# A decoder layer on eight cores: the first stage's rounding, GpSimd's subtractions and three further moves

## The chip, the cores and the metric

One Trainium2 chip, eight cores, one program. Each core makes 256 of the 2048 output rows and reads some rows before its own for keys, values and the convolution. The cores don't talk to each other. The metric is the device time of the slowest core, in microseconds (us); lower is better. PE stands for TensorE, DVE for VectorE, ACT for ScalarE, POOL for GpSimd, SP for SyncE, whose queue issues nearly all DMAs.

## The reference

All tensors are float32; D_MODEL is 1024, the sequence 2048, 12 heads of 64 in three groups with (window, dilation) = (128, 1), (512, 4), (2048, 16).

```python
ada = silu(c) @ w_ada + b_ada;  shift, scale, gate = split(ada, 3)
h = x * (1.0 + scale) + shift
q, k, v, z_attn, u_x, g_b, g_c, z_conv, g_mix_a, g_mix_b = split(h @ w_in + b_in)
o_attn = dilated_window_attention(q, k, v)          # three groups, mixed by their log-sum-exp
y_attn = (o_attn * silu(z_attn)) @ w_proj_attn
conv   = causal_depthwise_conv3(g_c * u_x)
y_conv = (g_b * conv * silu(z_conv)) @ w_proj_conv
merged = sigmoid(g_mix_a) * y_attn + sigmoid(g_mix_b) * y_conv
x = layer_norm(ALPHA * x + gate * (merged @ w_out + b_out))
```

## The kernel before

**Split products.** Products run in a reduced float32 format (fp32r). Each operand is split in two: a high part, which is the value rounded to fp32r, and a low part, which is the value minus its high part. A product is three products: high by high, high by low, low by high (`three`, lines 635 to 644). So every weight tile of 128 x 1024 that lands in `w_raw` is rounded once into `w_hi` (line 997, on ACT, `round_w`) and subtracted once into `w_lo` (line 488). 84 tiles are split so; line 488 runs on DVE for 63 of them and on POOL for 21 (`on_pool`, lines 204 to 213: the tiles of u_x and every fourth of the other projection tiles).

**Order.** `plan()` writes one list of items, `SEQ_PE`, that every engine walks. PE does the items; ACT and DVE drain the accumulators behind it, do softmax and convolution, and after each item round or subtract the tiles that `splits_after` names for it. Each engine takes its instructions strictly in this order.

**First stage** (items "ph", k = 0 to 7, then the "ends"). For each of eight slices of 128 input features four transfers come in: a scale row block and a shift row block of `w_ada` (512 KB each), x transposed (`xr`, 384 KB), and a 128 x 1024 weight slice `ks` (512 KB). DVE reduces the two `w_ada` blocks against silu(c) into scale and shift (line 1230, `scale_of`, `shift_of`). ACT rounds the weight slice (997), makes h in place in `xr` (1040), rounds it into `hr` (1045) and copies the rounded part in another order into `h_hi` (1047). DVE subtracts `w_lo` (488) and `lr` (1204, `h_low`); POOL copies `lr` into `h_lo` (627, `nat_lo`). PE then does three steps of 18 products (690). Four `xr` buffers turn over: SP sends the x of slice k+4 once PE is done with slice k and `nat_lo` is counted (549).

**After it** come the fills q, k, u_x (ux), g_c (gc), g_b (gb), v1, z_conv (zc), z_attn (za), ga, gm, one weight tile each, 24 products. Between them stand "qt" items (894), which start from tiles `kt` and from q rounded by ACT; ACT and DVE drain them (1103, 1372). The far group's scores "S" 0 to 7 (747) multiply `qx` with residue blocks of x, `x3t_in`, two of them at each item, each 512 KB (581): two buffers, so the blocks of S a+1 are sent when S a is done. S 8 to 22 (761) are the pairs of the other two groups. After S, DVE adds the bias and takes the maximum (`bias_max`, 1292, 1296), ACT takes exp (`soften`, 1003), DVE inverts the sum (`invert`, 1300), ACT scales (`normalize`, 1009), PE transposes (T) and weighs values (V). Three accumulator banks turn over: an item waits until the drain of the item three places back has released its bank.

**Last** come "pc" (conv projection), "pa", "out" and the layer norm. DVE's release of bank after pc 1 stands behind a DMA round trip of `gate` and a few wide operations (1458 to 1463).

Of the kernel before, what the change touches and what calls it, by code (L numbers as in the profile page):

```python
# [53 lines left out]
GW3 = D  # L54
I3 = OWN // DIL3
# [148 lines left out]
def on_pool(s):  # L204
    kind, t = TILES[SPLITS[s]][:2]
    if kind == "ks":
        return False
    if kind == "in" and T_UX <= t < T_GB:
        return True
    return kind == "in" and s % 4 == 0  # L210


ON_POOL = [on_pool(s) for s in range(len(SPLITS))]
# [22 lines left out]


def lo_count(s, pool):
    return sum(ON_POOL[x] == pool for x in range(s + 1))

# [39 lines left out]
def build(nc, w_all, w_ada_t, xt_ext, x3_t, x3, x_own, cols_h, consts_h, b_out, ln_g, ln_b, out):  # L280
# [4 lines left out]
    with ExitStack() as top:  # L285
# [123 lines left out]
        x3t_sem = [sem(f"x3t_in{r}") for r in range(2)]  # L409
        x3_sem = [sem(f"x3_in{r}") for r in range(2)]  # L410
        acc_free = [sem(f"acc_free{b}") for b in range(NACC)]
        hi_done = sem("hi_done")
        lo_dve, lo_pool = sem("lo_dve"), sem("lo_pool")
# [71 lines left out]
        def split_lo(eng, tt_op, s, done):
            t = TILES[SPLITS[s]]
            eng.wait_ge(hi_done, s + 1)
            tt_op(raw_tile(t, w_lo), raw_tile(t, w_raw), hi_tile(t).bitcast(F32), ALU.subtract).then_inc(done, 1)  # L488

# [26 lines left out]
        with nc.Block() as block:  # L516
            @block.sync
            def _(sp):
# [22 lines left out]
                for k in range(KT):  # L541
# [3 lines left out]
                    if k == 0:  # L545
                        sp.dma_start(ada_w[0][:, 1], w_ada_t[0, 1]).then_inc(ada_in[1][0], 16)
# [4 lines left out]
                    if k:  # L551
                        sp.dma_start(ada_w[k % ADA_ROOM][:, 1], w_ada_t[k, 1]).then_inc(ada_in[1][k % ADA_ROOM], 16)
# [13 lines left out]
                for frees, _, what, n in sorted(jobs):  # L566
# [13 lines left out]
                    if what == "x3t":  # L580
                        sp.dma_start(x3t_in[:, n % 2], x3_t[n]).then_inc(x3t_sem[n % 2], 16)
# [40 lines left out]
            @block.gpsimd  # L622
            def _(pool):
                nc.gpsimd.memset(kb_rows, 0.0).then_inc(rows_zeroed, 1)
                for k in range(KT):
                    pool.wait_ge(h_lo_done, k + 1)
                    nc.gpsimd.tensor_copy(natural(h_lo[:, k]), late(lr[:, k % X_ROOM], P - PART // DIL2)).then_inc(nat_lo, 1)  # L627
                for n in range(len(SEQ_PE)):
                    for s in splits_after(n):
                        if ON_POOL[s]:  # L630
                            split_lo(pool, nc.gpsimd.tensor_tensor, s, lo_pool)

            @block.tensor
            def _(pe):
# [15 lines left out]
                def features(n, it, cols_of):  # L650
# [5 lines left out]
                    pe.wait_ge(hi_done, split_no(t) + 1)  # L656
# [79 lines left out]
                def scores_of_far(a):  # L736
# [113 lines left out]
                for n, it in enumerate(SEQ_PE):  # L850
# [23 lines left out]
                    if it.kind == "qt":  # L874
# [11 lines left out]
                        pe.wait_ge(hi_done, split_no(t) + 1)  # L886
# [59 lines left out]
                    if it.kind == "pc":  # L946
# [4 lines left out]
                        pe.wait_ge(hi_done, split_no(t) + 1)  # L951
# [29 lines left out]
            def _(act):  # L981
# [49 lines left out]

                for k in range(KT):
                    if k:
                        act.wait_ge(hi_done, 1)
                        round_w(k)
# [4 lines left out]
                    nc.scalar.activation(x, x, ACT.Identity, bias=mod[:, KT + k:KT + k + 1], scale=mod[:, k:k + 1]).then_inc(h_ready, 1)  # L1040
                    act.wait_ge(h_ready, k + 1)
# [151 lines left out]
            def _(dve):  # L1193
# [51 lines left out]
                def h_low(k):  # L1245
                    dve.wait_ge(h_hi_done, k + 1)
# [378 lines left out]
```

## Time and profile before

| | us |
|---|---|
| median of 3 runs | 377.21 (376.09 to 395.12) |
| profiled execution, whole time | 377.58 |
| its span, slowest core (6) | 375.8 |
| spans of the eight cores | 370.4 to 375.8 |
| PE busy on core 6 | 351.8 (94%) |
| DVE, ACT, POOL busy on core 6 | 252.9, 203.9, 62.2 |

What lies around the span is 377.58 - 375.8 = 1.8 us. The line numbers of the rows are those of the kernel before. In a row of the timeline a group of like instructions has its start, how long it ran, and in brackets how long the engine stood idle ahead of it and what released it. PE's busy time is modelled from pipelined products, so gaps between items are read from the idle times in brackets.

### The profile page before, as it was taken

How to read it: one execution, taken by the hardware profiler on the slowest of the kernel's cores; microseconds unless marked ns; L12 is line 12 of the kernel's file. 1: busy time of each engine (PE TensorE's matmuls, PEld its weight loads, DVE VectorE, ACT ScalarE, POOL GpSimd, SP SyncE). 2: the span in 40 equal slices, each digit the busy share in tenths (PEclk: the TensorE clock that was granted, in tenths of full speed). 3: DMA queues.
4: the chain of work that ended last, by engine and by line, in shares of the span. 5: the costliest groups of instructions: out<-in, count | busy, mean ns of one | idle time of the engine just before them, and what ended most of it. 6: DMA issues, size and time to landing. Idle time of an engine off the chain costs nothing.

```text
span 375.8 us, 7333 instructions; the slowest of 8 cores (370.4 to 375.8 us)
## 1 busy us (share of the span) xinstructions
PE 351.8 (94%) x2865; PEld 317.0 (84%) x2865; DVE 252.9 (67%) x447; ACT 203.9 (54%) x353; POOL 62.2 (17%) x34
## 2 busy tenths in 40 slices
PE   7779989999799999999889999999999999999991
PEld 6669879988788778787677779899999999999881
DVE  3877776754953247583858746576999936967867
ACT  2274749868533445554465645958647536442811
POOL 0111114222422022031222200201220220000000
PEclk9989999999999999999989999999999999999997
DMA  6999999956977999895735646355667597754002
GB/s 170 325 328 321 327 302 343 319 201 175 270 228 231 294 318 263 281 289 174 278 118 200 250 143 251 112 173 204 242 205 243 157 303 226 300 205 133 0 0 112
DMA packets 24136, 84.68 MB, mean 225 GB/s; under 512 B 2292, under 2 KB 3236, under 8 KB 23976
## 3 DMA queue, kind: packets, MB, share of 16 engines
q1 hardware_dynamic: 23960, 84.17, 68.9%
q8 instruction: 23, 0.38, 0.4%
q14 instruction: 9, 0.07, 0.1%
q10 hardware_dynamic: 144, 0.07, 0.1%
HBM read 83.15 MB, written 1.08 MB: 224 GB/s over the span
## 4 chain that ended last, share of the span: by engine, by line
PE 75%; DMA 11%; DVE 7%; ACT 2%; issue 2%; SPq 2%; DVEq 0%; ACTq 0%
PE acc L638 16%; PE acc L643 15%; PE acc L640 15%; DMA w_raw<-in_w_all 7%; PE score L747 4%; DMA flow<-in_x_t 4%; PE outp L799 3%; PE score L974 3%; PE acc L690 3%; PE acc L925 2%; DVE xr L1207 2%; PE outp L690 2%; PE score L690 2%; DVE wide L1207 1%; PE acc L912 1%
## 5 line engine op out<-in xcount | busy, mean ns | idle before, releaser
L488 DVE TENSOR_TENSOR w_lo<-w_raw,w_hi 128x1024 fp32r<-128x1024 f32 x63 | 84.6, 1351 | 46.7 <-ACT w_hi L997 46.1
L997 ACT CAST w_hi<-w_raw 128x1024 fp32r<-128x1024 f32 x83 | 85.9, 1047 | 54.7 <-DMA w_raw<-in_w_all 27.3
L488 POOL TENSOR_TENSOR w_lo<-w_raw,w_hi 128x1024 fp32r<-128x1024 f32 x21 | 51.6, 2458 | 190.8 <-ACT w_hi L997 190.8
L638 PE MATMUL acc<-h_hi,w_hi 128*128 128x256 f32 (+2 forms) x432 | 64.7, 292 | 1.9 <-ACTq L1151 1.8
L638 PEld LDWEIGHTS acc<-h_hi,w_hi 128*128 128x128 f32 x432 | 55.7, 190 | 10.0 <-issue 6.6
L643 PE MATMUL acc<-h_hi,w_lo 128*128 128x256 f32 (+2 forms) x432 | 62.2, 287 | 0.0
L640 PE MATMUL acc<-h_lo,w_hi 128*128 128x256 f32 (+2 forms) x432 | 62.0, 287 | 0.0
L643 PEld LDWEIGHTS acc<-h_hi,w_lo 128*128 128x128 f32 x432 | 57.1, 193 | 0.0
L640 PEld LDWEIGHTS acc<-h_lo,w_hi 128*128 128x128 f32 x432 | 56.9, 193 | 0.0
L1003 ACT ACTIVATE prob<-prob,neg_m 128x128 f32<-128x128 f32 (+2 forms) x24 | 10.9, 456 | 39.8 <-DVE neg_m L1296 39.8
L747 PE MATMUL score<-flow,wide 128*64 128x128 f32 x256 | 15.7, 276 | 3.0 <-DMA flow<-in_x_t 3.0
L627 POOL CAST h_lo<-lr 128x384 fp32r<-128x384 f32 x8 | 10.2, 1273 | 50.6 <-DVE lr L1204 50.6
L747 PEld LDWEIGHTS score<-flow,wide 128*64 128x64 f32 x256 | 13.9, 137 | 4.3 <-issue 4.2
L1207 DVE SCALAR_TENSOR_TENSOR xr<-u,cols,xr 128x256 f32<-128x256 f32 x16 | 16.0, 1000 | 0.6
L799 PE MATMUL outp<-flow,prob_t 128*64 128x512 f32 x64 | 15.5, 605 | 0.0
L690 PE MATMUL acc<-cv_hi,w_hi 128*128 128x256 f32 x48 | 9.2, 303 | 6.2 <-ACT cv_hi L1045 6.2
L690 PEld LDWEIGHTS acc<-cv_hi,w_hi 128*128 128x128 f32 x48 | 7.8, 200 | 8.2 <-ACT cv_hi L1045 5.0
L1398 DVE TENSOR_SCALAR wide<-acc,mod 128x128 f32<-128x128 f32 x32 | 10.9, 402 | 3.7 <-PE acc L912 3.6
L1165 ACT ACTIVATE wide<-acc,cols 128x256 f32<-128x256 f32 x16 | 7.5, 471 | 10.6 <-PE acc L643 10.6
L1130 ACT ACTIVATE wide<-acc,mod 128x128 f32<-128x128 f32 x32 | 12.0, 454 | 0.1
L1204 DVE TENSOR_TENSOR lr<-xr,cv_hi 128x768 fp32r<-128x768 f32 (+1 forms) x16 | 11.0, 686 | 0.7 <-ACT cv_hi L1045 0.6
L1207 DVE SCALAR_TENSOR_TENSOR u<-acc,cols,ux 128x258 f32<-128x258 f32 x8 | 3.9, 486 | 10.3 <-PE acc L643 10.2
(211 smaller groups left out, 601.5 us busy)
## 6 DMA issues: line engine op xcount, KB each, us to landing
w_raw<-in_w_all SPq DMA_DIRECT2D x40, 1024.0 KB, 7.1
flow<-in_x_t SPq DMA_DIRECT2D x16, 512.0 KB, 6.3
flow<-in_x SPq DMA_DIRECT2D x16, 512.0 KB, 5.9
wide<-in_w_ada_t SPq DMA_DIRECT2D x12, 512.0 KB, 13.8
flow<-in_w_ada_t SPq DMA_DIRECT2D x8, 512.0 KB, 10.2
w_raw<-in_w_all SPq DMA_DIRECT2D x7, 512.0 KB, 15.1
xr<-in_xt_ext SPq DMA_DIRECT2D x8, 384.0 KB, 12.6
xr<-in_w_ada_t SPq DMA_DIRECT2D x2, 512.0 KB, 4.4
```

The source lines that it names most:

```text
L488: tt_op(raw_tile(t, w_lo), raw_tile(t, w_raw), hi_tile(t).bitcast(F32), ALU.subtract).then_inc(done, 1)
L638: nc.tensor.matmul(to, w[0](k), x[0](k), start=(first and k == 0), stop=False, skip_group_check=True)
L640: nc.tensor.matmul(to, w[0](k), x[1](k), start=False, stop=False, skip_group_check=True)
L643: mm = nc.tensor.matmul(to, w[1](k), x[0](k), start=False, stop=(last and k == n - 1), skip_group_check=True)
L690: return nc.tensor.matmul(to, toks if u.values else w, w if u.values else toks, start=(first_of_bank and k == 0 and step == 0), stop=(k == ...
L747: mm = nc.tensor.matmul(to[r * HEAD:(r + 1) * HEAD, 0:J3], qx[:, k, 2 * a + r], x3t_in[:, r, k], start=(k == 0), stop=(k == KT - 1), skip_ ...
L799: mm = nc.tensor.matmul(outp[r * R3:(r + 1) * R3, half], pt[:, r * R3:(r + 1) * R3], x3_in[:, r, half * 512:(half + 1) * 512], start=True, ...
L974: mm = nc.tensor.matmul(y_ps[piece][:, 0:cols_n], toks, (hi, hi, lo)[step][:, first:first + cols_n], start=(k == 0 and step == 0), stop=(k ...
L997: nc.scalar.copy(hi_tile(t), raw_tile(t, w_raw)).then_inc(hi_done, 1)
L1130: nc.scalar.activation(px_rows(it.a, k), acc[:, BANK_OF[n], k * P:(k + 1) * P], ACT.Identity, scale=mod[:, k:k + 1], bias=mod[:, KT + k:KT ...
L1204: return nc.vector.tensor_tensor(o, a, b, op)
L1207: return nc.vector.scalar_tensor_tensor(out=o, in0=a, scalar=s, in1=b, op0=op0, op1=op1)
```

## The change

- **First stage, weight slices.** DVE rounds the slices 1 to 7 (it did slice 0 before), counted by a new semaphore `ks_hi_done`. DVE's order in a slice is now: round, subtract, `h_low`, scale of k+1, shift of k+1.
- **First stage, h.** ACT writes the rounded h directly from x, and then h itself in place; it no longer rounds h in a second pass. After each slice it copies the low part of the slice before into `h_lo` (`keep_low`), in POOL's stead.
- **DMA order.** The shift block is sent ahead of x.
- **POOL** has no subtraction and no copy left; DVE subtracts all 84 tiles.
- **x blocks.** `x3t_in` has four buffers (`X3T_ROOM`): two in `flow`, one at the end of `xr`, one in `gate_w3`. The blocks of S a are sent after S a-2; those of S 0 and S 1 before the first S.
- **exp of the pairs** (`late_exp`). Where a fill follows S 8 to 22, ACT does exp after it has drained the fill, and DVE inverts after its part of the fill.

```diff
             # SP
+                jobs.append((POS["S", r // 2 - 2, 0] if r >= X3T_ROOM else POS["v2", 2, 0] if r == 2 else -1, 1, "x3t", r))
-                jobs.append((POS["S", r // 2 - 1, 0] if r >= 2 else -1, 1, "x3t", r))
                     sp.dma_start(ada_w[k % ADA_ROOM][:, 0], w_ada_t[k, 0])...
+                    sp.dma_start(ada_w[k % ADA_ROOM][:, 1], w_ada_t[k, 1])...
                     sp.dma_start(xr[:, k % X_ROOM], xt_ext[k])...
-                    if k:
-                        sp.dma_start(ada_w[k % ADA_ROOM][:, 1], w_ada_t[k, 1])...
             # GpSimd
-                for k in range(KT):
-                    pool.wait_ge(h_lo_done, k + 1)
-                    nc.gpsimd.tensor_copy(natural(h_lo[:, k]), late(lr[:, k % X_ROOM], ...)).then_inc(nat_lo, 1)
-                for n in range(len(SEQ_PE)):
-                    for s in splits_after(n):
-                        if ON_POOL[s]:
-                            split_lo(pool, nc.gpsimd.tensor_tensor, s, lo_pool)
             # ScalarE
+                def keep_low(k):
+                    act.wait_ge(h_lo_done, k + 1)
+                    nc.scalar.copy(natural(h_lo[:, k]), late(lr[:, k % X_ROOM], ...)).then_inc(nat_lo, 1)
                 for k in range(KT):
-                    if k:
-                        act.wait_ge(hi_done, 1)
-                        round_w(k)
                     act.wait_ge(x_in[k], 16)
                     act.wait_ge(summed, 2 * k + 2)
-                    nc.scalar.activation(x, x, ACT.Identity, bias=..., scale=...).then_inc(h_ready, 1)
-                    nc.scalar.copy(h, x).then_inc(h_hi_done, 1)
+                    nc.scalar.activation(h, x, ACT.Identity, bias=..., scale=...).then_inc(h_hi_done, 1)
+                    nc.scalar.activation(x, x, ACT.Identity, bias=..., scale=...).then_inc(h_ready, 1)
                     nc.scalar.copy(natural(h_hi[:, k]), late(h[:, 0:LATE], ...)).then_inc(nat_hi, 1)
+                    if k:
+                        keep_low(k - 1)
+                keep_low(KT - 1)
                 for n, it in enumerate(SEQ_PE):
-                    if before and before.kind == "S":
+                    late_exp = before and before.kind == "S" and before.a in PAIRS and it.kind in FILLS
+                    if before and before.kind == "S" and not late_exp:
                         for a in tiles_of(before):
                             soften(a)
...
+                    if late_exp:
+                        for a in tiles_of(before):
+                            soften(a)
                     for s in splits_after(n):
                         round_w(s)
             # VectorE
                 for k in range(KT):
+                    if k:
+                        dve.wait_ge(ks_in[k], 16)
+                        nc.vector.tensor_copy(hi_tile(("ks", k)), raw_tile(("ks", k), w_raw)).then_inc(ks_hi_done, 1)
                     split_w(k)
+                    h_low(k)
                     if k < KT - 1:
                         scale_of(k + 1)
-                    h_low(k)
-                    if k < KT - 1:
                         shift_of(k + 1)
```

Three places in the order of instructions. First DVE, one slice of the first stage (the slice k = 1). Before:

```order
L488 TENSOR_TENSOR w_lo<-w_raw,w_hi 128x1024
L1230 ISA wide,mod<-wide,c_row,b_scale 128x1024
L1230 ISA mod 128x1
L1204 TENSOR_TENSOR lr<-xr,cv_hi 128x768
L1230 ISA wide,mod<-wide,c_row,cols 128x1024
L1230 ISA mod 128x1
```

The same slice on DVE in the changed kernel:

```order
L1256 CAST w_hi<-w_raw 128x1024
L1189 TENSOR_TENSOR w_lo<-w_raw,w_hi 128x1024
L1189 TENSOR_TENSOR lr<-xr,cv_hi 128x768
L1215 ISA wide,mod<-wide,c_row,b_scale 128x1024
L1215 ISA mod 128x1
L1215 ISA wide,mod<-wide,c_row,cols 128x1024
L1215 ISA mod 128x1
```

The rounding has come in at the head, and scale and shift of the next slice both stand behind `h_low` now.

Second ACT around S 10 (the second pair) and the fill ux 5 that follows it. `prob` is the softmax tile, `ux<-acc` the drain of the fill, `wide<-outp` the copy after V 6. Before:

```order
L1124 COPY wide<-outp 128x4x128
L1003 ACTIVATE prob,den<-prob,neg_m 128x256 x2
L1149 ACTIVATE ux<-acc,cols 128x258
L997 CAST w_hi<-w_raw 128x1024
L1009 ACTIVATE prob<-prob,rden 128x256 x2
```

The same place on ACT in the changed kernel:

```order
L1106 COPY wide<-outp 128x4x128
L1131 ACTIVATE ux<-acc,cols 128x258
L981 ACTIVATE prob,den<-prob,neg_m 128x256 x2
L975 CAST w_hi<-w_raw 128x1024
L987 ACTIVATE prob<-prob,rden 128x256 x2
```

The drain has moved ahead of the two exp.

Third SP, from the end of the first stage to S 1. `in_x_t` are the x blocks of S, `in_w_all` pairs of weight tiles, `in_x` the x blocks of V. Before:

```order
L538 DMA w_raw<-in_w_all 128x2x1024
L581 DMA flow<-in_x_t 128x1024 x2
L538 DMA w_raw<-in_w_all 128x2x1024 x2
L583 DMA flow<-in_x 128x1024 x2
L538 DMA w_raw<-in_w_all 128x2x1024 x3
L581 DMA flow<-in_x_t 128x1024 x2
```

The same stretch on SP in the changed kernel:

```order
L524 DMA w_raw<-in_w_all 128x2x1024
L566 DMA flow<-in_x_t 128x1024 x2
L566 DMA gate_w<-in_x_t 128x1024
L524 DMA w_raw<-in_w_all 128x2x1024 x2
L566 DMA xr<-in_x_t 128x1024
L568 DMA flow<-in_x 128x1024 x2
L524 DMA w_raw<-in_w_all 128x2x1024 x3
L566 DMA flow<-in_x_t 128x1024 x2
```

The two blocks of S 1 are sent before S 0; one of them stands ahead of the first weight pair after the first stage.

## Rows read from the trace of the kernel before

**Rows 1.** The page's first part: busy us, share of the span, instructions, per engine.

```profile
PE 351.8 (94%) x2865; PEld 317.0 (84%) x2865; DVE 252.9 (67%) x447; ACT 203.9 (54%) x353; POOL 62.2 (17%) x34
```

**Rows 2.** The cores, one of the eight: span, mean granted TensorE clock.

```profile
core 1: 375.2 us, clock 0.985
```

**Rows 3.** Stretches of core 6: busy time by engine, granted clock, DMA share, GB/s.

```profile
25.00:57.00 32.00, 30.31 (x218) 28.28 (x218) 23.34 (x32) 18.41 (x21) 5.77 (x5) 0.99 1.00 319
...
191.70:196.40 4.70, 4.64 (x26) 4.64 (x27) 1.07 (x5) 3.24 (x7) 2.38 (x1) 0.64 0.36 147
...
270.00:300.00 30.00, 30.00 (x252) 29.98 (x252) 28.67 (x36) 19.43 (x26) 4.98 (x2) 1.00 0.64 208
```

**Rows 4.** Timeline of PE, core 6: start, us, what [idle ahead, releaser].

```profile
185.30 0.70 PE L761 MATMUL score<-k,q 64*128 64x256 f32 x4 [1.17 <-DVE top_s L1292]
...
191.76 1.22 PE L638 MATMUL acc<-h_hi,w_hi 128*128 128x258 f32 x8 [1.82 <-ACTq L1151]
```

**Rows 5.** Waits, core 6: us in total, times, longest.

```profile
PE score L747 <- DMA flow<-in_x_t: 3.0, 2, 2.1
```

**Rows 6.** Timeline of DVE, core 6, in the first stage.

```profile
12.31 0.43 DVE L1262 CAST w_hi<-w_raw 128x512 fp32r<-128x512 f32 x1 [0.24 <-DMA w_raw<-in_w_all]
...
52.37 1.23 DVE L488 TENSOR_TENSOR w_lo<-w_raw,w_hi 128x1024 fp32r<-128x1024 f32 x1 [2.12 <-ACT w_hi L997]
53.51 1.28 DVE L1230 CUSTOM_DVE_ANT_0 wide<-wide,c_row,b_scale 128x1024 f32<-128x1024 f32 x1
...
54.71 0.95 DVE L1204 TENSOR_TENSOR lr<-xr,cv_hi 128x768 fp32r<-128x768 f32 x1
```

**Rows 7.** Timeline of ACT, core 6, at the end of the first stage.

```profile
51.28 1.05 ACT L997 CAST w_hi<-w_raw 128x1024 fp32r<-128x1024 f32 x1 [3.48 <-DMA w_raw<-in_w_all]
...
57.94 1.02 ACT L1040 ACTIVATE xr<-xr,mod 128x768 f32<-128x768 f32 x1
...
59.86 0.90 ACT L1047 CAST h_hi<-cv_hi 128x384 fp32r<-128x384 f32 x1
60.56 2.01 ACT L997 CAST w_hi<-w_raw 128x1024 fp32r<-128x1024 f32 x2
...
66.67 1.25 ACT L1086 ACTIVATE k<-score,cols 128x512 f32<-128x512 f32 x2
```

**Rows 8.** Timeline of PE, core 6: the first qt item.

```profile
68.65 0.39 PE L894 MATMUL score<-o_hi,w_hi 64*128 64x256 f32 x2
```

**Rows 9.** Timeline of ACT, core 6, among the qt items.

```profile
74.82 1.05 ACT L997 CAST w_hi<-w_raw 128x1024 fp32r<-128x1024 f32 x1 [0.92 <-DMA w_raw<-in_w_all]
...
78.01 0.59 ACT L1092 ACTIVATE k<-acc,cols 128x384 f32<-128x384 f32 x1 [1.03 <-PE acc L643]
```

**Rows 10.** Timeline of ACT on core 1, the same place as the last row.

```profile
77.53 0.59 ACT L1092 ACTIVATE k<-acc,cols 128x384 f32<-128x384 f32 x1 [1.55 <-PE acc L643]
```

**Rows 11.** Timelines of POOL and DVE, core 6, ahead of S 10.

```profile
178.79 2.40 POOL L488 TENSOR_TENSOR w_lo<-w_raw,w_hi 128x1024 fp32r<-128x1024 f32 x1 [8.49 <-ACT w_hi L997]
...
178.90 3.08 DVE L1207 SCALAR_TENSOR_TENSOR xr<-u,cols,xr 128x256 f32<-128x256 f32 x2
```

**Rows 12.** Groups by shape, core 6: busy us, mean ns of one, idle before.

```profile
L488 DVE TENSOR_TENSOR w_lo<-w_raw,w_hi 128x1024 fp32r<-128x1024 f32 x63 | 84.6, 1351 | 46.7 <-ACT w_hi L997 46.1
L488 POOL TENSOR_TENSOR w_lo<-w_raw,w_hi 128x1024 fp32r<-128x1024 f32 x21 | 51.6, 2458 | 190.8 <-ACT w_hi L997 190.8
```

**Rows 13.** Timeline of ACT, core 6: the table load after the last exp.

```profile
239.29 1.28 ACT L1155 ACT_TABLE_LOAD   x1
```

**Rows 14.** Waits of PE on core 1: us in total, times, longest.

```profile
PE acc L638 <- ACTq L1151: 1.8, 1, 1.8
PE acc L638 <- DVE wide L1204: 1.7, 1, 1.7
PE score L761 <- DVE top_s L1292: 1.2, 1, 1.2
PE score L747 <- DMA flow<-in_x_t: 0.8, 2, 0.6
```

More of the change, by code:

```diff
@@ L54 @@
 GW3 = D
+X3T_ROOM = 4
 I3 = OWN // DIL3
@@ L202 @@
 HI = 5
[L204 to L213, printed above, removed]
 NACC = 3
@@ L235, in kv_count @@
     return sum((it.kind in ("k", "v1")) for it in SEQ_PE[:n + 1])
-def lo_count(s, pool):
-    return sum(ON_POOL[x] == pool for x in range(s + 1))
 def freed_at(pair):
@@ L408, in build @@
         cols_in, consts_in = sem("cols_in"), sem("consts_in")
-        x3t_sem = [sem(f"x3t_in{r}") for r in range(2)]
+        x3t_sem = [sem(f"x3t_in{r}") for r in range(X3T_ROOM)]
         x3_sem = [sem(f"x3_in{r}") for r in range(2)]
         acc_free = [sem(f"acc_free{b}") for b in range(NACC)]
-        hi_done = sem("hi_done")
-        lo_dve, lo_pool = sem("lo_dve"), sem("lo_pool")
+        hi_done, ks_hi_done = sem("hi_done"), sem("ks_hi_done")
+        lo_done = sem("lo_done")
         mod_ready = sem("mod_ready")
@@ L479, in wait_lo, with wait_hi @@
             s = split_no(t)
-            eng.wait_ge(lo_pool if ON_POOL[s] else lo_dve, lo_count(s, ON_POOL[s]))
+            eng.wait_ge(lo_done, s + 1)
+        def wait_hi(eng, t):
+            s = split_no(t)
+            eng.wait_ge(ks_hi_done, s + 1) if s < KT else eng.wait_ge(hi_done, s + 1 - KT)
         def wait_item(eng, *key):
             eng.wait_ge(item_done, POS[key] + 1)
[L485 to L488, printed above, removed]
         def token_view(a, dil):
@@ L697, in k_step @@
                             pe.wait_ge(h_hi_done, k + 1)
-                            pe.wait_ge(hi_done, k + 1) if k else pe.wait_ge(hi_first, 1)
+                            pe.wait_ge(ks_hi_done, k + 1) if k else pe.wait_ge(hi_first, 1)
                         if step == 1:
@@ L1030, in take_o @@
                     ins.then_inc(o_ready[g], 1)
+                def keep_low(k):
+                    act.wait_ge(h_lo_done, k + 1)
+                    nc.scalar.copy(natural(h_lo[:, k]), late(lr[:, k % X_ROOM], P - PART // DIL2)).then_inc(nat_lo, 1)
                 for k in range(KT):
-                    if k:
-                        act.wait_ge(hi_done, 1)
-                        round_w(k)
                     act.wait_ge(x_in[k], 16)
@@ L1233, in split_w @@
                 def split_w(s):
-                    if not ON_POOL[s]:
-                        split_lo(dve, nc.vector.tensor_tensor, s, lo_dve)
+                    t = TILES[SPLITS[s]]
+                    wait_hi(dve, t)
+                    tt_op(raw_tile(t, w_lo), raw_tile(t, w_raw), hi_tile(t).bitcast(F32), ALU.subtract).then_inc(lo_done, 1)
                 def scale_of(k):
@@ L1354, in _ @@
                 for n, it in enumerate(SEQ_PE):
-                    if n and SEQ_PE[n - 1].kind == "S":
-                        for a in tiles_of(SEQ_PE[n - 1]):
+                    scored = tiles_of(SEQ_PE[n - 1]) if n and SEQ_PE[n - 1].kind == "S" else ()
+                    late_exp = scored and scored[0] in PAIRS and it.kind in FILLS
+                    if not late_exp:
+                        for a in scored:
                             invert(a)
@@ L1485, in _ @@
                         merged_lo(KT // 2 - 1)
+                    if late_exp:
+                        for a in scored:
+                            invert(a)
                     for s in splits_after(n):
```

38 lines of the change are left out of this document (20 added, 18 removed).

## The prediction

> **What bounds the kernel now.** I read the page's first part, then the cores, then the stretches of core 6, then PE's waits and the engines around each. PE is busy 351.8 us, 94%, against 67% for DVE, 54% for ACT and 17% for POOL [rows 1]. So only what PE waits for is worth anything, wherever PE is dense. The first stage is the exception: from 25 to 57 us the DMA share is 1.00 at 319 GB/s [rows 3], so there the transfers set the pace. Core 6 is the slowest (375.8 us) and core 1 is close behind (375.2) [rows 2]; both must be followed, because a gain that core 1 lacks makes core 1 the end.
>
> Behind the first stage, PE's long idle times on core 6 are: S 1 and S 2 waiting for x blocks, 3.0 us in two waits [rows 5]; S 10 waiting 1.17 for DVE's maximum and the fill behind it waiting 1.82 for ACT [rows 4]. After that last wait the granted clock is 0.64 over 4.7 us [rows 3], a mean of the levels 1.2 and 2.4 GHz; what this cost is (1 - 0.64) x 4.7 = 1.7 us. On core 1 PE waits 0.8, 1.2 and 1.8 us at the same three places, and 1.7 us in pc 4, whose bank DVE releases [rows 14]; that release, behind `gate`, is not touched.
>
> **The change, part by part.** The sum goes by the profiled execution, 377.58, of which 1.8 lie around the span; the median of the runs is 377.21, so the profile is a usual run.
>
> *First stage.* A slice brings 1920 KB, 1.966 MB; at 319 GB/s [rows 3] slices land 1.966 / 0.319 = 6.16 us apart. DVE's round has now five steps. Rounding 1024 columns: not shown on DVE, but 512 take 0.43 [rows 6]; bounds 0.43 (width costs nothing) and 1.05 (ACT's price for the whole, [rows 7]); I take twice 0.43, 0.86, since it is the same operation. With subtraction 1.23, `h_low` 0.95 and two sums of 1.28 [rows 6] that is 0.86 + 1.23 + 0.95 + 2.56 = 5.60 (5.17 to 5.79). DVE keeps up, with 0.56 to spare, and the landing stays the pace.
>
> What then changes is the tail behind a landing. Before, slice 6 cost ACT 1.05 of rounding before DVE could subtract at 52.37 [rows 6, 7], and h came behind the rounding; now rounding and h run on two engines, and one pass of about 0.85 is gone. PE can start a slice about 1.05 + 0.85 = 1.9 us sooner. But it doesn't carry on: the next thing is ACT's row of rounding and drains. Before, ACT starts the two fill tiles at 60.56, ends the k drain at 66.67 + 1.25 = 67.9 [rows 7], and PE starts the first qt item at 68.65 with no idle ahead [rows 8]. Now slice 6 lands by 51.28 [rows 7], DVE's round ends at 51.28 + 5.60 = 56.9 with the sums for slice 7, and ACT owes h, x (1.02 each, [rows 7]), the `h_hi` copy and two `keep_low`. A `keep_low` isn't shown on ACT; the copy of the same shape, 128x384, runs 0.90, and the next operation starts 0.70 after it (59.86 to 60.56, [rows 7]). So the row begins at 56.9 + 2.04 + 3 x 0.70 to 0.90 = 61.0 to 61.6, and nearer 60.9 if DVE's operations overlap as theirs do (52.37 + 1.23 = 53.60, and the next starts at 53.51, [rows 6]). That is 0.3 to 1.0 later than 60.56, against 68.65 - 67.9 = 0.7 that the drain had in hand. I take 0, between -0.5 and +0.5: PE's 1.9 turn into a wait ahead of the first qt item.
>
> The eight `keep_low` and the missing second rounding leave ACT's total there about as it was. SP's x of slice k+4 now waits for ACT's copy instead of POOL's; its queue has a full DMA load ahead (share 1.00, [rows 3]), which hides a late issue, and if that cover were gone each microsecond would cost one.
>
> *One x block ahead of the first weight pair.* 0.524 MB at 0.319 [rows 3] put the pair 1.64 us later. ACT waited for it already (0.92 at 74.82), so it rounds 1.64 later, less the 1.03 it later waits for PE [rows 9]: +0.6 on core 6. On core 1 that reserve is 1.55 [rows 10]: +0.1. If the pair's packets ran beside those of the block, it would be 0. The Trainium skill ("DMA: Bandwidth & Descriptors", Queues, rings and completion order) says that each DMA engine takes descriptors in ring order, though completion isn't first in, first out; by that the block delays the pair and the +0.6 stands. No row before shows it.
>
> *x blocks.* With four buffers those of S 1 are sent before S 0 and those of S a after S a-2, so the waits at S 1 and S 2 go: -3.0 on core 6 [rows 5], -0.8 on core 1 [rows 14]. At least S 2's two blocks (1.05 MB, 3.3 us at 319 GB/s) still have one S round more than before. Bounds: all of it, or only the longest of the two, 2.1 [rows 5], if the transfers between are what is late.
>
> *POOL's 21 subtractions go to DVE.* The pair of operations ahead of S 10 takes 3.08 while POOL subtracts 2.40 from 178.79 on [rows 11]. Two-input operations of 1024 and 768 columns take 1.23 and 0.95 alone [rows 6], 0.28 per 256 columns and 0.11 besides; so one of 256 costs about 0.4, the pair 0.8, at most 1.0, and at least 2.1 were lost beside POOL. DVE's 63 subtractions show the same: mean 1.351 [rows 12] against 1.23 alone [rows 6]. Now DVE is 2.1 faster there, but does that tile's 1.23 itself: 0.9 net, of the 1.17 that PE waited [rows 4]. Taken: -0.9 on both cores; bounds -1.17 and 0 (if DVE meets the tile just ahead of the maximum).
>
> In total DVE gains 21 x 1.23 + 7 x 0.86 = 32 us, less (1.351 - 1.23) x 63 = 8 on its own subtractions and perhaps as much on other two-input operations: 252.9 becomes 269 to 277, 72 to 74% of the span. The densest stretch is 270 to 300 us, where DVE has 28.67 of 30 and POOL 4.98 in two operations [rows 3]. DVE takes over two there, 2.5 us, and loses the two collisions, which cost about as much as POOL's time; I take 0. Without that relief 28.67 + 2.46 is over 30, and tiles that stand ready ahead of PE would shrink by 1.1 us.
>
> *exp of the pairs.* The drain of ux 5 stands ahead of both exp now, so PE's 1.82 goes (1.8 on core 1, [rows 14]), and with it the fall of the clock: -1.8 - 1.7. DVE's inversion and ACT's scaling move behind the fill; T and V of that pair stand items later. Where a sigmoid drain precedes an exp, ACT must load tables twice more, 2 x 1.28 [rows 13]; ACT has 46% idle [rows 1], and banks turn over three items apart, so nothing; bare it would be 2.6.
>
> **Sum.** Core 6: 375.8 + 0 + 0.6 - 3.0 - 0.9 - 1.8 - 1.7 = 369.0. Core 1: 375.2 + 0 + 0.1 - 0.8 - 0.9 - 1.8 - 1.7 = 370.1, if the clock costs it the same (an estimate from core 6). So core 1 becomes the end, because its pc 4 wait stays: 370.1 + 1.8 = 371.9, or 1.4% less.
>
> **Rivals.**
> - *The clock falls in the new wait.* PE is idle up to 1.9 us ahead of the first qt item. For: 1.82 of idle at 191.76 was followed by 0.64 [rows 3, 4]. Against: that wait came after a second one (1.17), this one comes alone. It costs another 1.7: 373.6. The Trainium skill ("TensorE: Matmul & The Clock Gate", Part 1: The HAM clock gate) says the throttled clock is the default and that activity releases it; by that a new idle stretch may bring the lower clock back.
> - *Slower: DVE becomes the pace of the first stage.* It decides where DVE's round passes 6.16: waits in the round, as for h's rounding ahead of `h_low`, would do it. Each 0.1 us over costs 0.1 x 7 slices = 0.7. Core 1 wins 375.2 - 370.1 = 5.1, so from 6.16 + 5.1 / 7 = 6.9 on nothing is left; at 7.2 us it is 371.9 + 1.04 x 7 = 379.2. For: `h_low` waits for ACT, and ACT for DVE's sums. Against: the sums of a slice stand a whole round ahead.
> - *More is won.* The 1.9 us carry through the first qt item (if ACT's row starts before 60.56), or pc 4's 1.7 [rows 14] vanishes since DVE meets no POOL. One of the two on the slowest core, with core 6 at 369.0 as the floor of the second: 371.9 - 1.9 = 370.0, or about 369.0 + 1.8 = 370.8; both together 369.0.
>
> **How the numbers follow.** The forecast (371.9, its own range 370.9 to 373.0 from the bounds of the first stage and of S 10) gets 0.50, the clock 0.20, more won 0.22, slower pace 0.08. The range runs from 368.8, below both gains together, to 374.8, the clock's 373.6 with 0.6 + 0.6 for the pair and the first stage at their upper ends; it leaves out most of the last case and the far ends of the others. About 2% is what a measurement of this kernel can tell from no change: 377.21 x 0.98 = 369.7. Below that lies most of "more won" in its strong form and little else: faster 0.19. Above 384.8 lies only a round over about 8 us: slower 0.03. Within: 0.78.
>
> **What would show it.** Right: ACT starts on the two fill tiles near 60.6 to 61.2, and the first qt item starts near 68.65 with an idle time of 1 to 2 us ahead; no wait for `x_t` at S 1 and S 2; S 10 idle under 0.5; no idle and granted clock 1.00 behind S 10; POOL near 0; DVE's subtractions at a mean of 1.23 to 1.25 and DVE at 269 to 277; the slowest core still has its pc 4 wait. Wrong: DVE's rounding over 1.05, or rounds more than 6.2 apart in the first stage; PE waiting for `w_lo` behind DVE from 250 us on; the weight pair hurting more than 0.6, as idle time of ACT among the qt items and of PE behind it; or the idle time of S 1, S 2 and S 10 turning up at the next item instead.

## The result, and the profile after

| | before | changed |
|---|---|---|
| median | 377.02 us (21 runs) | 373.68 us (21 runs) |
| profiled execution, slowest core | core 6, 375.8 us | core 2, 373.4 us |

The ratio is 0.9923, with a 95% interval of 0.9899 to 0.9946: 0.8% faster, where 1.4% (371.9 us) was forecast. The time lies in the range 368.8 to 374.8 and within 2% of before; the gain is about half of the forecast. Ratios and means over cores leave out executions in which cores of one die showed a lower clock and took some per cent longer: 2 of the 21 here, 2 of the 4 of pool_back below. The page's first part of the changed kernel answers to [rows 1]:

```profile
PE 352.7 (94%) x2865; PEld 317.1 (85%) x2865; DVE 258.3 (69%) x475; ACT 206.3 (55%) x356; POOL 0.5 (0%) x5
```

POOL is empty, and DVE rose by 5.4 us only. The stretches of core 6 that answer to [rows 3], and one more from 77.9 us on:

```profile
25.00:57.00 32.00, 30.75 (x223) 28.70 (x222) 27.81 (x38) 18.64 (x22) 0.00 (x0) 1.00 1.00 323
77.90:82.60 4.70, 4.70 (x32) 4.34 (x33) 3.04 (x6) 2.57 (x5) 0.00 (x0) 0.64 0.75 281
185.00:190.00 5.00, 5.00 (x40) 4.28 (x40) 3.49 (x13) 4.51 (x12) 0.00 (x0) 1.00 0.86 283
270.00:300.00 30.00, 30.00 (x252) 29.98 (x252) 24.19 (x33) 18.92 (x24) 0.00 (x0) 1.00 0.78 240
```

The first stage is bound by transfers as before. Behind S 10 the clock is full now, but a stretch at 0.64 (a mean of the levels 1.2 and 2.4 GHz) has come up at 77.9 us, among the qt items. From 270 to 300 us DVE has 24.2 of 30 us where 28.7 stood. PE's timeline on core 6, in order: the first and the fourth qt item (0 and 3), S 10, gc 5, S 14 and pc 4:

```profile
65.89 0.39 PE L872 MATMUL score<-o_hi,w_hi 64*128 64x256 f32 x2 [0.45 <-issue]
...
77.89 0.39 PE L872 MATMUL outp<-o_hi,w_hi 64*128 64x256 f32 x2 [1.79 <-issue]
...
181.23 0.70 PE L739 MATMUL score<-k,q 64*128 64x256 f32 x4 [0.23 <-DVE top_s L1282]
...
185.63 1.21 PE L616 MATMUL acc<-h_hi,w_hi 128*128 128x258 f32 x8
...
196.74 0.70 PE L739 MATMUL score<-k,q 64*128 64x256 f32 x4 [0.69 <-DVE top_s L1282]
...
323.66 1.22 PE L616 MATMUL acc<-cv_hi,w_hi 128*128 128x256 f32 x8 [1.61 <-DVE wide L1189]
```

S 10's wait fell from 1.17 to 0.23, and gc 5 has none, as against 1.82 [rows 4]; no wait for `x_t` is left. New are 1.79 at qt 3, 0.69 at S 14, and 1.61 at pc 4 on this core. The first two stand on every core (means 1.71 and 0.68), the last on five of the eight.

Which core is slowest changes from run to run, so one core's waits are a poor account of the whole. I therefore took, for each item of PE's list, the time at which PE ended it, averaged over the eight cores of the profiled execution, and subtracted it from that of before. This lead of PE, in us:

| behind item | changed | block_behind | dve_sub_later | pool_back | no_late_exp | stage_undone | combined2 |
|---|---|---|---|---|---|---|---|
| end of first stage | 3.1 | 3.3 | 3.6 | 2.9 | 3.2 | 1.5 | 3.4 |
| qt 0 | 1.9 | 1.9 | 2.5 | 1.5 | 1.9 | 1.5 | 2.1 |
| qt 3 | -0.1 | 1.9 | 2.0 | 0.9 | -0.2 | 1.5 | 2.1 |
| k 1 | -0.5 | 1.9 | 1.8 | 0.9 | 0.0 | 1.5 | 2.1 |
| S 2 | 0.5 | 2.9 | 2.8 | 1.9 | 1.0 | 2.5 | 3.1 |
| S 10 | 1.6 | 4.0 | 3.8 | 1.9 | 2.1 | 3.5 | 3.8 |
| gc 5 | 4.4 | 6.7 | 6.6 | 4.7 | 2.3 | 6.3 | 6.6 |
| gc 6 | 3.6 | 5.9 | 5.8 | 4.8 | 2.4 | 5.5 | 6.7 |
| pc 4 | 2.4 | 5.9 | 6.1 | 4.3 | 2.4 | 5.2 | 5.9 |

A step from one row to the next within a column is what a place cost or gave. A column as a whole is one execution against one, and carries about 1 us of chance: the cores of the profiled execution of before average 372.9, those of 17 other runs of it 371.8. In the first row the chance shows: stage_undone has the first stage of before and still ends it 1.5 us sooner, so about 1.6 of the changed column's 3.1 are the change's own. combined2's column is its slowest execution of seven (371.52 against a median of 368.45). The changed column tells the story: the lead of 3.1 us behind the first stage is gone, and 0.5 more, by k 1; S 2, S 10 and gc 5 give 4.9; S 14, what follows it, and pc 4 take 2.0 back.

### The profile page after: what moved, and what is told of

Its sections match the earlier page's. It is cut to its first block, busy times and chain, and to the rows that moved or that the text cites. A ratio compares the mean times of both kernels' runs of the same rounds, so it can differ in the third digit from the quotient of the medians.

```text
span 373.4 us, 7333 instructions; the slowest of 8 cores (367.7 to 373.4 us)
## 1 busy us (share of the span) xinstructions
PE 352.7 (94%) x2865; PEld 317.1 (85%) x2865; DVE 258.3 (69%) x475; ACT 206.3 (55%) x356; POOL 0.5 (0%) x5
## 4 chain that ended last, share of the span: by engine, by line
PE 60%; DMA 20%; DVE 10%; issue 3%; SPq 3%; ACT 3%; DVEq 0%; ACTq 0%
DMA w_raw<-in_w_all 17%; PE acc L616 14%; PE acc L618 12%; PE acc L621 12%; PE score L725 4%; PE outp L777 3%; PE score L952 3%; DMA gate_d<-c_row 3%; DVE w_lo L1189 2%; PE acc L903 2%; DVE wide L1192 2%; ACT w_hi L975 1%; PE acc L890 1%; PE outp L802 1%; PE outp L952 1%
## 5 line engine op out<-in xcount | busy, mean ns | idle before, releaser
L1189 DVE TENSOR_TENSOR w_lo<-w_raw,w_hi 128x1024 fp32r<-128x1024 f32 x84 | 101.7, 1223 | 47.7 <-ACT w_hi L975 46.7
L975 ACT CAST w_hi<-w_raw 128x1024 fp32r<-128x1024 f32 x76 | 78.4, 1046 | 38.7 <-PE acc L621 22.1
L616 PE MATMUL acc<-h_hi,w_hi 128*128 128x256 f32 (+2 forms) x432 | 66.1, 296 | 0.6 <-ACTq L1060 0.4
L616 PEld LDWEIGHTS acc<-h_hi,w_hi 128*128 128x128 f32 x432 | 56.8, 192 | 8.7 <-issue 6.7
L1022 ACT ACTIVATE cv_hi<-xr,mod 128x768 fp32r<-128x768 f32 (+1 forms) x8 | 8.0, 1003 | 22.2 <-DMA xr<-in_xt_ext 15.0
L668 PE MATMUL acc<-cv_hi,w_hi 128*128 128x256 f32 x48 | 9.0, 298 | 3.2 <-DVE w_hi L1248 2.0
L668 PEld LDWEIGHTS acc<-cv_hi,w_hi 128*128 128x128 f32 x48 | 7.4, 192 | 5.3 <-issue 4.6
L616 PE MATMUL acc<-cv_hi,w_hi 128*128 128x256 f32 x64 | 9.2, 286 | 2.4 <-DVE wide L1189 1.4
L1290 DVE RECIPROCAL rden<-den 128x1 f32<-128x1 f32 x24 | 3.9, 163 | 9.7 <-ACT prob L981 9.4
L616 PEld LDWEIGHTS acc<-cv_hi,w_hi 128*128 128x128 f32 x64 | 8.2, 191 | 2.8 <-DVE wide L1189 1.7
L987 ACT ACTIVATE prob<-prob,rden 128x128 f32<-128x128 f32 (+2 forms) x24 | 10.0, 448 | 0.2
L1364 DVE TENSOR_SCALAR wide<-outp,mod 128x256 f32<-128x256 f32 x8 | 4.5, 646 | 6.8 <-PE outp L872 6.8
```

The source lines that it names most:

```text
L616: nc.tensor.matmul(to, w[0](k), x[0](k), start=(first and k == 0), stop=False, skip_group_check=True)
L668: return nc.tensor.matmul(to, toks if u.values else w, w if u.values else toks, start=(first_of_bank and k == 0 and step == 0), stop=(k == ...
L975: nc.scalar.copy(hi_tile(t), raw_tile(t, w_raw)).then_inc(hi_done, 1)
L1189: return nc.vector.tensor_tensor(o, a, b, op)
```

## The experiments

The lines of the changed kernel are named by it. Ratios are to the kernel before, measured beside it, with 95% intervals.

**Does the weight pair stop PE at qt 3?** What the profile shows there on core 6, first ACT, then DVE:

```profile
71.33 0.45 ACT L1054 ACTIVATE q<-acc,bq 128x256 f32<-128x256 f32 x1
74.35 1.05 ACT L975 CAST w_hi<-w_raw 128x1024 fp32r<-128x1024 f32 x1 [2.57 <-DMA w_raw<-in_w_all]
75.31 1.19 ACT L1085 ACTIVATE wide<-outp,mod 128x256 f32<-128x256 f32 x2
```

```profile
75.43 1.23 DVE L1189 TENSOR_TENSOR w_lo<-w_raw,w_hi 128x1024 fp32r<-128x1024 f32 x1 [2.54 <-ACT w_hi L975]
76.58 1.11 DVE L1364 TENSOR_SCALAR wide<-outp,mod 128x256 f32<-128x256 f32 x2
```

ACT waits 2.57 us for the pair; before it was 0.92 [rows 9]. The drain of qt 1 stands behind that on ACT. On DVE the drain of qt 1 stands behind the subtraction of the same tile, and ends at 76.58 + 1.11 = 77.69; PE starts qt 3 at 77.89, though the page calls its wait "issue".

*block_behind.* 

> The changed kernel, with one x block of S 1 (r = 3) sent behind the next two weight pairs and not ahead of the first. Theory 1: PE loses what the first stage won at the qt 3 item, because ACT waits there for the weight pair (2.57 us on core 6) and the drain of qt 1 stands behind that rounding. Then the pair lands 1.64 us sooner (0.524 MB at 0.319 MB/us), PE's idle time of 1.8 at qt 3 falls to about 0.2 and the half clock behind it goes: about 1.6 to 2.3 us less than the changed kernel, a ratio of 0.986 to 0.989 to the kernel before. Rival: the row of rounding and drains on ACT before the qt items sets the pace, and the pair is not what is waited for: then nothing changes, 0.992.

```diff
-jobs.append((... POS["v2", 2, 0] if r == 2 else -1, 1, "x3t", r))
+jobs.append((... POS["v2", 2, 0] if r >= 2 else -1, 1, "x3t", r))
```

0.9842 (0.9802 to 0.9881). The step at qt 3 is gone and so is the half clock, and S 1 still doesn't wait. On the same core:

```profile
73.12 1.05 ACT L975 CAST w_hi<-w_raw 128x1024 fp32r<-128x1024 f32 x1 [0.57 <-DMA w_raw<-in_w_all]
```

On the mean over the eight cores the rounding of the pair starts at 72.4, against 74.5 in the changed kernel. Of these 2.1 us, 0.3 stand already at the last slice's rounding (54.6 against 55.0): counted from there the pair comes 17.7 us later here and 19.5 in the changed kernel, so one x block of 0.524 MB ahead cost 1.8 us.

*round_later.* 

> The changed kernel, with ACT's rounding of the u_x 0 tile placed behind the drains of qt items 1 to 4 (PE needs that tile 14 us later). The pair lands as in the changed kernel. Theory 1 (the drain stands behind a rounding that waits for a transfer): the idle time of 1.8 us at qt 3 goes wholly and so does the fall of the clock; 2.0 to 2.6 us less than the changed kernel, ratio 0.985 to 0.988. Rival (the transfer itself is the pace, whatever ACT's order): PE waits for the same tile later, in front of u_x 0 or k 1, and the ratio stays at 0.992.

```diff
-NOT_SOONER = {KT + 2: POS["q", 2, KA - 1], KT + 4: POS["v2", 2, 0]}
+NOT_SOONER = {KT + 2: POS["q", 2, KA - 1], KT + 4: POS["v2", 2, 0], KT + 6: POS["qt", 4, 1]}
```

0.9868 (0.9825 to 0.9911). The transfer alone isn't the pace: late, but with the drains ahead of it, it costs PE nothing. This edit moves DVE's subtraction of the tile along with ACT's rounding, so it doesn't say which of the two drains held PE.

*dve_sub_later* takes them apart. 

> The changed kernel, with only DVE's subtraction of the u_x 0 tile (which POOL made before) placed behind DVE's drains of qt items 1 to 4; ACT's order and all transfers as in the changed kernel. Theory: at qt 3 PE waits for two drains of qt 1, ACT's behind its rounding (done at 76.5 us on core 6) and DVE's behind the subtraction of 1.23 (done at 77.7): without the subtraction PE starts qt 3 1.2 us sooner, its wait falls from 1.8 to 0.6, and the clock doesn't fall: 1.4 to 1.9 us less than the changed kernel, ratio 0.987 to 0.989. Rival: the late pair alone holds PE through ACT's drain, and DVE's is no later: 0.992.

```diff
-for s in splits_after(n):
+late = POS["qt", 4, 1]
+for s in [x for x in splits_after(n) if x != KT + 6] + [KT + 6] * (n == late):
     split_w(s)
```

0.9887 (0.9833 to 0.994), as the theory had it, though the interval overlaps that of the changed kernel; the traces decide. With transfers and ACT's order untouched, PE's idle time at qt 3 falls from 1.71 to 0.36 on the mean, while ACT waits for the pair 2.23 instead of 2.50: most of the stall was DVE's subtraction of 1.23 us. Not all: on core 5, where ACT waits longest for the pair (3.94), PE still stands 1.81 at qt 3. On core 6 DVE's drain of qt 1 now runs ahead of ACT's rounding, and from 77.9 to 82.6 the clock is 1.00 (rows of ACT, of DVE, and the stretch):

```profile
73.80 1.06 ACT L975 CAST w_hi<-w_raw 128x1024 fp32r<-128x1024 f32 x1 [1.05 <-DMA w_raw<-in_w_all]
```

```profile
73.70 1.14 DVE L1364 TENSOR_SCALAR wide<-outp,mod 128x256 f32<-128x256 f32 x2
```

```profile
77.90:82.60 4.70, 4.13 (x30) 4.03 (x31) 3.54 (x6) 2.54 (x5) 0.00 (x0) 1.00 0.84 301
```

*two_rooms.* 

> The changed kernel, with two x buffers instead of four, sent as before. Theory 1: PE's waits at S 1 and S 2 come back (1.0 us in the mean over the cores, up to 3 on one), but no x block stands ahead of the weight pair, so the 1.8 at qt 3 and its fall of the clock go: in the mean 1 us less than the changed kernel, ratio 0.988 to 0.992. Rival (the pair isn't hurt by the block): only the waits come back, 1.0 us more, ratio 0.995.

```diff
-X3T_ROOM = 4
+X3T_ROOM = 2
-jobs.append((POS["S", r // 2 - 2, 0] if r >= X3T_ROOM else ..., 1, "x3t", r))
+jobs.append((POS["S", r // 2 - 1, 0] if r >= 2 else -1, 1, "x3t", r))
```

0.9878 (0.9843 to 0.9913): as the changed kernel's four rooms were sent, no gain of theirs can be shown. The waits for x blocks are back, 2.7 us on the worst core, and still the kernel isn't slower: its mean over cores is 3.5 below before, the changed kernel's 2.4.

**Is the first stage's gain worth anything?**

*first_only.* 

> The first stage's changes alone (DVE rounds, ACT writes h at once, shift ahead of x, keep_low on ACT); subtractions on POOL as before, two x buffers, exp as before. Theory 1: PE leaves the first stage about 3 us sooner and gives back all but the 1.0 us of reserve that ACT had behind the pair: 0.5 to 1.2 us gained in all, ratio 0.997 to 0.999. Rival (the first stage's gain carries): 3 us, ratio 0.992. Rival of the prediction (nothing passes the first qt item): 1.000.

The edit is the first stage's part of the diff, without `X3T_ROOM`, `late_exp` and the change of `on_pool`. 0.9983 (0.9953 to 1.0013): no difference can be shown, and the 3 us of the rival are excluded.

*stage_undone.* 

> The changed kernel with the x block behind the pairs (as in block_behind, 0.984) and the first stage as it was before: ACT rounds, h in two passes, POOL copies h's low part, shift behind x. Theory 1 (the first stage's gain carries as soon as the weight pair isn't late): 1.9 us more than block_behind, ratio 0.988 to 0.990, PE's end of the first stage 3 us later and 1.9 us later at the first qt item. Rival (the row on ACT and the pair swallow it even then): 0.984.

The edit is the other way round: the first stage's lines of before, in block_behind. 0.9871 (0.9812 to 0.993) against 0.9842. Theory 1 expected 1.9 us; the mean over cores, each against its own runs of before, is 3.7 less for this kernel and 4.4 less for block_behind, so the first stage is worth 0.6 us with some tenths of uncertainty. That part of theory 1 fell: the row on ACT does swallow most. The table shows it by steps: from the end of the first stage to qt 0, block_behind loses 1.4 of its lead and stage_undone none, which leaves 1.9 against 1.5.

**What did emptying POOL bring?**

*pool_back.* 

> The changed kernel, with the 21 subtractions on POOL again (the copies of h's low part stay on ACT). Theory: DVE's pair ahead of S 10 takes 3.1 again, not 1.0, and S 10 waits 1.2 and not 0.2: 0.9 us more at S 10. S 14 now stands behind the same pair of gc 5 without a slow clock to hide it, and waits about 1.5 to 1.8 in place of 0.7: in all 1.7 to 2.0 us more than the changed kernel, ratio 0.996 to 0.998. Rival: POOL's work is hidden and 26 us less on DVE are worth as much: 0.992 or less.

The edit puts `on_pool` and POOL's loop over `splits_after` back. 0.9873 (0.9824 to 0.9921, from two runs): the expected 0.996 to 0.998 is excluded, and the direction was wrong as far as two runs tell. S 10 waits 1.18 again, as expected, but S 14 not at all, since the subtraction after gc 5 isn't DVE's. The stall at qt 3 shrinks to 0.37 on the mean, because the u_x 0 tile is POOL's. The pair is no sooner here than in the changed kernel (74.52 against 74.35 on core 6), which bears dve_sub_later out. ACT on core 6, then PE:

```profile
74.52 1.05 ACT L995 CAST w_hi<-w_raw 128x1024 fp32r<-128x1024 f32 x1 [2.34 <-DMA w_raw<-in_w_all]
...
76.75 0.39 PE L892 MATMUL outp<-o_hi,w_hi 64*128 64x256 f32 x2 [0.22 <-issue]
...
180.29 0.70 PE L759 MATMUL score<-k,q 64*128 64x256 f32 x4 [1.18 <-DVE top_s L1302]
```

*block_pool.* 

> The changed kernel with the x block behind the pairs and the 21 subtractions on POOL again. Theory: DVE's subtraction of the u_x 0 tile, which stood ahead of its drain of qt 1, hurts only where the pair is late; here it isn't, so what is left is 0.9 us more at S 10 and 0.9 less at S 14 and behind it: no difference to block_behind, ratio 0.983 to 0.986. Rival (26 us less on DVE cost PE time all along): 0.980 or less; rival (the port shared with POOL costs more than DVE's extra work): 0.987 or more.

The two edits together: 0.9882 (0.9815 to 0.9948), against 0.9842. The intervals overlap; the means over cores are 3.8 and 4.4 below before. No sign that 26 us less on DVE are worth anything, nor that they cost much.

**The exp, and the tail.**

*no_late_exp.* 

> The changed kernel, with exp and inversion of the pairs ahead of the fill's drain again. Theory: the order on ACT alone made PE wait at gc 5, so the idle time of 1.8 us there comes back and with it the stretch at lower clock (1.0 us in the mean over the cores), while the new wait at S 14 (0.7) goes, since PE arrives later: 2.0 to 2.8 us more than the changed kernel, ratio 0.998 to 1.000 to the kernel before. Rival: with POOL empty DVE finishes the maxima sooner, so exp is done before the drain and nothing comes back: 0.992.

```diff
-late_exp = before and before.kind == "S" and before.a in PAIRS and it.kind in FILLS
+late_exp = False
```

0.9974 (0.9941 to 1.0007). The wait is back, to a hundredth:

```profile
185.88 1.28 PE L616 MATMUL acc<-h_hi,w_hi 128*128 128x258 f32 x8 [1.83 <-ACTq L1133]
```

*wide_last.* 

> The changed kernel, with DVE's three wide operations on gate and the residual (1.2 us each) moved from pc 1 behind the start of the output projection. Theory: the bank of pc 1 comes free 4.7 us sooner, so PE's wait at pc 4 (0.8 to 1.9 us on four of eight cores, the slowest among them) goes on every core: 0.7 us less in the mean over the cores, 1.0 to 1.5 on the slowest, ratio 0.988 to 0.990. Rival: the weight pairs behind the gate round trip on SP's queue are what is late; then PE waits for w_hi or w_lo in pc 3 to pc 5 instead, and the ratio stays at 0.992.

```diff
-if it.kind == "pc" and it.a == 1:      # bo_bc * gate, y = ALPHA * y + bo_bc
+if n == POS["out", 0, WHOLE_K]:        # bo_bc * gate
+if it.kind == "out" and it.b == WHOLE_K and it.a in (1, 2):   # y of one half each
```

0.9924 (0.9898 to 0.9951): nothing gained. The wait at pc 4 went on all cores, but the wide operations now hold up the subtraction of an output tile, and all cores wait there:

```profile
352.30 0.50 PE L952 MATMUL score<-w_lo,h_hi 128*128 128x512 f32 x1 [1.31 <-DVE w_lo L1189]
```

*combined.* 

> The changed kernel with four moves together: the x block r = 3 behind the pairs, the u_x 0 rounding behind the qt drains, the wide operations behind the start of the output projection, and DVE's subtractions after gc 4 and gc 5 placed behind the maxima of S 8 and S 12. Theory: the gains add where they don't overlap: 3.4 us in the mean for the pair (as measured alone), 0.7 at pc 4, 0.2 at S 10 and 0.7 at S 14; against the kernel before 5.8 + 1.6 = 7.4 in the mean over cores, and more on the slowest, ratio 0.975 to 0.980. Rival: with PE that much ahead the transfers become late elsewhere (pairs, x blocks of V) and the sum stays at 0.984.

Beside the edits above, the places of two subtractions: `NOT_SOONER` gets `34: POS["S", 8, 0], 37: POS["S", 12, 0]`. 0.9848 (0.9819 to 0.9878). S 14's wait is gone (the lead at gc 6 was 6.9), but the place chosen for the wide operations gave 1.8 back behind pc 4 (a lead of 7.0 there, 5.2 at the end), as in wide_last.

*combined2.* 

> As combined, but DVE's three wide operations stand one each behind the products of pc 2, pc 4 and pc 6, not behind the start of the output projection, where they held up the subtraction of an output tile (PE waited 1.3 us for w_lo, and 0.3 of lower clock). Theory: that wait goes and pc 4's stays away: 1.6 us less than combined, ratio 0.979 to 0.982. Rival: with one wide operation in each second pc item DVE falls behind (0.42 + 1.23 + 1.23 = 2.88 us against PE's 2.88), and a wait of 0.5 to 1.5 stands at pc 6, pc 7 or pa: 0.983 to 0.985.

```diff
+if it.kind == "pc" and it.a == 2:        # behind the product: bo_bc * gate
+if it.kind == "pc" and it.a in (4, 6):   # behind the product: y of one half each
```

0.979 (0.9738 to 0.9842), median 368.45: the fastest kernel here, ahead of the changed kernel by more than the two intervals. The waits at qt 3, S 14, pc 4 and out are gone on core 6. Its three longest waits now follow; the first and the last stand at the kernel's start, and the one of 1.8 stands at pc 0 on cores 2 and 6. On core 6 ACT had waited 6.46 for a weight pair ahead of it; why that pair was late isn't shown:

```profile
PE acc L811 <- DVE w_hi L1199: 2.2, 1, 2.2
PE acc L616 <- ACTq L1149: 1.8, 1, 1.8
PE acc L668 <- DVE w_hi L1248: 1.4, 1, 1.4
```

## Why the prediction was half right

- **First stage, term 0: right within its bounds, or 0.1 beyond.** The rounding took 0.69 us (forecast 0.86, bounds 0.43 to 1.05), and DVE waits 1.16 and 0.50 us for the next slice, so the landing stayed the pace:

```profile
49.00 0.69 DVE L1256 CAST w_hi<-w_raw 128x1024 fp32r<-128x1024 f32 x1 [1.16 <-DMA w_raw<-in_w_all]
...
54.73 0.69 DVE L1256 CAST w_hi<-w_raw 128x1024 fp32r<-128x1024 f32 x1 [0.50 <-DMA w_raw<-in_w_all]
```

```profile
58.51 2.00 ACT L975 CAST w_hi<-w_raw 128x1024 fp32r<-128x1024 f32 x2
```

 ACT's row starts 9.5 us behind the landing of slice 6 (58.51 - 49.00); before it was 9.3 (60.56 - 51.28, [rows 7]): 0.2 later, where 0.3 to 1.0 was forecast. The times that were named as signs still missed: on core 6 ACT's row starts at 58.51 (60.6 to 61.2 was forecast) and qt 0 at 65.89 (68.65), mostly because slice 6 landed by 49.00 and not by 51.28. That isn't the change's doing: on the mean over cores the rounding of that slice starts at 50.2 in the profile of before, at 49.2 in the changed kernel, and at 48.9 in stage_undone, which has the first stage of before. Of the 1.6 us that the stage itself won, most went again by qt 0, in waits of 0.50 in q 0 and 0.45 at qt 0 (means over cores), and first_only and stage_undone put the worth at 0 to 0.6, where 0 was taken, between -0.5 and +0.5.
- **The pair behind the x block, +0.1 to +0.6: this step failed.** It reads "so it rounds 1.64 later, less the 1.03 it later waits for PE". The delay itself was 1.8 (block_behind against the changed kernel), near the 1.64. That the block delays the pair at all is what the Trainium skill ("DMA: Bandwidth & Descriptors", Queues, rings and completion order) has of each engine's descriptors, taken in ring order, and the runs agree: the pair comes 19.5 us behind the last slice with the block ahead, 17.7 without. What failed is the reserve. It was read on ACT alone. PE needs both drains of qt 1, and DVE's had got a subtraction of 1.23 ahead of it, that of u_x 0, one of POOL's 21. So the path was pair, rounding, subtraction, DVE's drain: PE waited 1.79 on core 6, and the clock went to 0.64 over 4.7 us. From qt 0 to k 1 the changed kernel lost 2.3 us on the mean; block_behind, with the pair in time, lost nothing, and dve_sub_later, with the pair late and DVE free, 0.7, about the +0.6 that the sum had for ACT's side.
- **POOL's subtractions, -0.9 at S 10: right there (1.17 to 0.23 on core 6, and 0.95 on the mean), wrong as a whole.** The part looked for the one place where POOL held DVE up, and not at the 21 places where DVE now has 1.23 more. Two of these stand on PE's path: u_x 0 at qt 3, and the one after gc 5, ahead of the maxima of S 12 for which S 14 waits:

```profile
191.79 0.35 DVE L1413 TENSOR_SCALAR xr<-u,cols 128x256 f32<-128x256 f32 x1
192.18 1.00 DVE L1192 SCALAR_TENSOR_TENSOR xr<-u,cols,xr 128x256 f32<-128x256 f32 x2
193.22 1.23 DVE L1189 TENSOR_TENSOR w_lo<-w_raw,w_hi 128x1024 fp32r<-128x1024 f32 x1
194.36 0.68 DVE L1384 COPY wide<-outp 128x512 f32<-128x512 f32 x1
```

 The pair of operations takes 1.00 as forecast, instead of 3.08 [rows 11]. S 14 and the items just behind it then cost 0.8 on the mean (4.4 to 3.6 in the table). It takes both changes to make that wait: in pool_back, with PE early but the subtraction on POOL, S 14 waits nothing, and in no_late_exp, with the subtraction on DVE but PE 1.8 later at gc 5, nothing either.
- **DVE's total, 269 to 277: too high.** It is 258.3. The by-form groups of core 6 show why:

```profile
L1189 DVE TENSOR_TENSOR w_lo<-w_raw,w_hi 128x1024 fp32r<-128x1024 f32 x84 | 101.8, 1224 | 46.2 <-ACT w_hi L975 45.3
...
L1192 DVE SCALAR_TENSOR_TENSOR xr<-u,cols,xr 128x256 f32<-128x256 f32 x16 | 7.8, 484 | 0.6
...
L1256 DVE CAST w_hi<-w_raw 128x1024 fp32r<-128x1024 f32 x7 | 4.9, 695 | 5.5 <-DMA w_raw<-in_w_all 5.5
```

 Subtractions rose by 101.8 - 84.6 = 17.2 [rows 12] and rounding by 4.9, but the 16 convolution operations halved from 16.0 to 7.8: four of their eight pairs had taken 3.05 to 3.08 beside POOL, the other four 1.00. Further groups fell by 7 together, the sums of the first stage most (9.8 to 7.7 and 8.5 to 7.7), then `u<-u,consts` (4.4 to 1.8) and `xr<-xr,sg` (5.0 to 3.4). That these too had stood beside POOL is likely, but not shown.
- **x blocks, -0.8 to -3.0: right** (1.0 on the mean; that is also what the same waits came to on the mean of before).
- **exp of the pairs, -3.5: right in kind, 0.7 too large.** The table gives 2.8; the clock's part was 1.7 on core 6 and 1.0 on the mean, as the clock had fallen on four of the eight cores only. no_late_exp confirms place and size of the wait.
- **pc 4's wait stays: right; that it makes the slowest core: in part.** On core 2, the slowest, it is 1.45, but that core also has the longest wait at qt 3:

```profile
78.17 0.58 PE L872 MATMUL outp<-o_hi,w_hi 64*128 64x256 f32 x2 [2.54 <-issue]
...
325.94 1.22 PE L616 MATMUL acc<-cv_hi,w_hi 128*128 128x256 f32 x8 [1.45 <-DVE wide L1189]
```

 On core 6, which is not the slowest, pc 4 waits 1.61. Why it can't simply be moved, wide_last shows.

The sum was made for two cores of one execution, and the slowest core is each time another: over 19 runs the slowest lies 2.8 us above the mean of the eight (372.15 to 369.38). The rival "the clock falls in the new wait" had the right mechanism at the wrong place: not ahead of qt 0 (waits of 0.6 in q 0 and 0.45 at qt 0 on core 6) but ahead of qt 3. That the median, 373.68, lies beside this rival's 373.6 is luck: its price came in at another place, and other terms missed as well (exp 0.7 too large, 0.8 at S 14 not in the sum).

## What to carry to other kernels

When an engine is emptied, the work doesn't arrive as a sum of microseconds but as one instruction at each of many places in another engine's strict order: look at every such place for a drain behind it that the bound engine waits for, not just at the place where the old engine was in the way. A reserve ahead of a late transfer has to be read on all engines that a consumer waits for; the least of them counts. And before a transfer is sent early, see what stands behind it in the queue: here the early block cost 1.8 us of a pair that was already waited for, and sending it three transfers later kept its whole gain.

## What the runs showed of the hardware

One DMA of 0.524 MB ahead delayed the one behind it by 1.8 us (19.5 against 17.7 behind the last slice's rounding), little more than its bytes take at the rate of the first stage (0.524 / 0.323 = 1.6). Rounding 1024 fp32 columns on DVE took 0.69 us while 512 had taken 0.43 [rows 6], so by these two the second 512 columns cost 0.26 and about 0.17 is fixed (an estimate). A DVE operation with two inputs over 256 columns took 1.54 on core 6 where POOL was subtracting (half of 3.08, [rows 11]) and 0.48 alone. On core 6, after 1.79 us of idle at qt 3 the granted clock was 0.64 over the next 4.7 us, a mean of the two levels, the same as after the 1.82 at gc 5 before; the waits of 0.66 and 0.67 at later qt items in dve_sub_later were followed by no fall. An idle time of that length doesn't always bring it: before, all eight cores stood 1.82 to 1.83 at gc 5, and the clock fell on four of them (1, 4, 5 and 6) and stayed at 1.00 on the others. In the changed kernel core 4 kept it behind 1.76 at qt 3:

```profile
78.04 0.39 PE L872 MATMUL outp<-o_hi,w_hi 64*128 64x256 f32 x2 [1.76 <-issue]
```

```profile
78.30:83.00 4.70, 4.70 (x42) 4.39 (x40) 2.63 (x6) 2.17 (x4) 0.00 (x0) 1.00 0.80 278
```
